# Expert loop of a mixture-of-experts step: combination products, gate transposes and gather placed between weight units, and a reordered last stage

### Which function is being tuned?

```python
def expert_block(args):
    tok, e = args
    gu = h[tok] @ w_gate_up[e] + b_gate_up[e]      # 1024 -> 2048
    return clamped_swiglu(gu) @ w_down[e] + b_down[e]
y = lax.map(expert_block, ...)                     # 32 experts
y = y * slot_w[:, None]
moe = jnp.zeros_like(h).at[slot_tok].add(y)        # combination, back to rows
x = x + gate * moe                                 # gated residual
out = rms_norm(x, g_final)
```

### What was edited?

The combination products of an expert are issued behind units 0, 1 and 2 of the next one, the gate transposes behind unit 4, and the gather for the next expert between units 9 and 10. VectorE adds the rows of expert i-1 at the start of block i. Some PSUM banks change places (`MORE`, and `YX` for the extra rows of a big block). Behind the last expert the gating of the sums so far stands between the two halves of the swish, the root is taken with its bias on ScalarE, so VectorE adds nothing between square and root, the table of the root is asked for earlier by an extra root, and the preparation of an overflow block is done only if there is one. The core of the diff:

```diff
-    GU, XG, YB, GT, MORE, AT = (6, 7), 0, 5, 3, (4, 1), 4
+    GU, XG, YB, GT, MORE, AT, YX = (6, 7), 0, 5, 3, (5, 4), 4, 1
...
         expert_block(NE - 1)
+        nc.scalar.activation(stat[:, 64:65], stat[:, 65:66], ACT.Sqrt)
...
-            a.wait_ge(S["fin_ready"], 2 * t + 1)
-            nc.scalar.activation(stat[:, 59 + t:60 + t], stat[:, 56 + t:57 + t], ACT.Sqrt).then_inc(S["fin_root"], 1)
-            a.wait_ge(S["fin_ready"], 2 * t + 2)
+            a.wait_ge(S["fin_ss"], t + 1)
+            nc.scalar.activation(stat[:, 59 + t:60 + t], stat[:, 56 + t:57 + t], ACT.Sqrt, bias=stat[:, 65:66]).then_inc(S["fin_root"], 1)
+        for t in range(NT):
+            a.wait_ge(S["fin_ready"], t + 1)
...
         def expert_block(i):      # VectorE
+            add_rows(i - 1)
             half(i, 0)
             half(i, 1)
             prepare(i + 1)
             turn_x(i + 1)
-            add_rows(i)
...
+        add_rows(LAST - 1)
         half(LAST, 0)
-        half(LAST, 1)
-        prepare(LAST + 1)
         v.wait_ge(S["z_added"], LAST * NT)
         for t in range(NT):
             last = nc.vector.tensor_tensor(acc[:, t, :], acc[:, t, :], gate_f[:, t // 2, :], ALU.mult)
         step(last)
+        half(LAST, 1)
         for t in range(NT):
             last = nc.vector.tensor_tensor(x[:, t, :], x[:, t, :], acc[:, t, :], ALU.add)
...
         for t in range(NT):
-            v.wait_ge(S["fin_ss"], t + 1)
-            nc.vector.tensor_scalar(stat[:, 56 + t:57 + t], stat[:, 56 + t:57 + t], EPS, None, ALU.add).then_inc(S["fin_ready"], 1)
             v.wait_ge(S["fin_root"], t + 1)
...
-        def combine(i, more=False):
-
-            for t in range(NT):
-                if t == 2:
-                    pe.wait_ge(S["z_added"], i * NT + 1)
...
+        def combine(i, t, more=None):
+
+            if t == 0:
+                pe.wait_ge(S["head_done"], i + 1)
+                pe.wait_ge(S["y_copied"], i + 1)
+                if more is not None:
+                    pe.wait_ge(S["more_slots_ready"], more + 1)
+                    pe.wait_ge(S["more_copied"], more + 1)
+            elif t == 2:
+                pe.wait_ge(S["z_added"], i * NT + 1)
...
+        def gather_next(i):
+
+            pe.wait_ge(S["block_ready"], i + 2)
+            gather((0, 1), ps[:, XG, :]).then_inc(S["gathered"], 1)
...
+        def expert_block(i, before=True, more=None, following=True):
 
             pe.wait_ge(S["block_ready"], i + 1)
             bias_products((0, 1))
-            pe.wait_ge(S["z_added"], i * NT)
-            turn_gates(gate_of).then_inc(S["slots_turned"], 1)
...
             pe.wait_ge(S["xT_ready"], i + 1)
             for n in range(8):
                 unit_here_moe(i, n)
                 gate_up_products(i, n).then_inc(S["unit_used"], 1)
...
+                if before and n < NT:
+                    combine(i - 1, n, more)
+                elif n == 4:
+                    pe.wait_ge(S["z_added"], i * NT)
+                    turn_gates(gate_of).then_inc(S["slots_turned"], 1)
+            down_units(i, (8, 9))
+            if following:
+                gather_next(i)
+            down_units(i, (10, 11))
...
         def big_block(i, b):
...
-            pe.wait_ge(S["z_added"], i * NT)
-            bias_products((2,))
-            turn_gates(gate_of).then_inc(S["slots_turned"], 1)
+            pe.wait_ge(S["y_copied"], i)
+            bias_products((2,), (0,))
             for n in range(8):
+                if n == 4:
+                    pe.wait_ge(S["z_added"], i * NT)
+                    bias_products((2,), (1,))
...
-                if n == 5:
+                if n < NT:
+                    combine(i - 1, n)
+                elif n == 4:
+                    turn_gates(gate_of).then_inc(S["slots_turned"], 1)
+                elif n == 6:
...
             for n in range(8, MOE_UNITS):
+                if n == 10:
+                    gather_next(i)
```

More of the change, by code:

```diff
@@ L902, in more_rows_out @@
         def more_rows_out(n):
-            nc.scalar.copy(y_more[:, :], ps[:, XG, :]).then_inc(S["more_copied"], 1)
+            nc.scalar.copy(y_more[:, :], ps[:, YX, :]).then_inc(S["more_copied"], 1)
         def first_block(i):
@@ L915, in expert_block @@
         def expert_block(i):
+            swish(i, 0)
             slots_out(i)
-            swish(i, 0)
             swish(i, 1)
@@ L921, in big_block @@
         def big_block(i, n):
-            slots_out(i)
             swish(i, 0)
             swish(n, 0, "more_")
+            slots_out(i)
             more_slots_out(n)
@@ L1241, in _ @@
         nc.vector.tensor_scalar(known[:, 0:NE], hot_e[:, 0:NE], own_id, None, ALU.mult).then_inc(S["order_hot"], 1)
+        nc.vector.memset(stat[:, 65:66], EPS)
         def turn_x(i):
@@ L1375, in big_block @@
             turn_x(i + 1)
-            add_rows(i)
-        first_block(0)
+        first_block(FIRST)
         for lo, hi, n in fori_runs():
@@ L1404, in _ @@
         with v.If(n_ovf > 0):
-            turn_x(NE)
+            prepare(LAST + 1)
+            turn_x(LAST + 1)
             with v.Fori(NE, n_ovf + NE) as i:
@@ L1416, in _ @@
         for t in range(NT):
-            v.wait_ge(S["fin_ss"], t + 1)
-            nc.vector.tensor_scalar(stat[:, 56 + t:57 + t], stat[:, 56 + t:57 + t], EPS, None, ALU.add).then_inc(S["fin_ready"], 1)
             v.wait_ge(S["fin_root"], t + 1)
-            step(nc.vector.reciprocal(stat[:, 48:49], stat[:, 59 + t:60 + t]))
-            nc.vector.scalar_tensor_tensor(x[:, t, :], x[:, t, :], stat[:, 48:49], gfin, ALU.mult, ALU.mult).then_inc(
+            step(nc.vector.reciprocal(stat[:, 62 + t:63 + t], stat[:, 59 + t:60 + t]))
+            nc.vector.scalar_tensor_tensor(x[:, t, :], x[:, t, :], stat[:, 62 + t:63 + t], gfin, ALU.mult, ALU.mult).then_inc(
                 S["fin_ready"], 1)
@@ L1749, in _, with bias_products @@
         bias_gu = bias_parts[:, 0:2 * D].rearrange("p (f q n) -> p f q n", f=2, q=4)
-        def bias_products(groups):
-            for f in range(2):
+        def bias_products(groups, halves=(0, 1)):
+            for f in halves:
                 for g in groups:
@@ L1811, in more_down_products @@
             return ins
-        def combine(i, more=False):
-            for t in range(NT):
-                if t == 2:
-                    pe.wait_ge(S["z_added"], i * NT + 1)
+        def combine(i, t, more=None):
[7 more added lines that the diff above has]
+                pe.wait_ge(S["z_added"], i * NT + 1)
+            for c in range(2):
+                r = slice(64 * c, 64 * c + 64)
+                ins = nc.tensor.matmul(ps[:, Z[t][c], :], gate_slots[r, t * P:(t + 1) * P], y_blk[r, :], start=True, stop=more is None)
+            if more is not None:
@@ L1818, in combine @@
                 for c in range(2):
                     r = slice(64 * c, 64 * c + 64)
[L1820 to L1826, removed]
@@ L1827, in combine, with unit_here_moe, down_units @@
-                ins.then_inc(S["z_done"], 1)
-        def head(i):
+                    ins = nc.tensor.matmul(ps[:, Z[t][c], :], more_slots[r, t * P:(t + 1) * P], y_more[r, :], start=False, stop=True)
+            ins.then_inc(S["z_done"], 1)
+        def unit_here_moe(i, n):
+            pe.wait_ge(moe_sem(n), moe_full(i, n))
+        def gather_next(i):
+            pe.wait_ge(S["block_ready"], i + 2)
+            gather((0, 1), ps[:, XG, :]).then_inc(S["gathered"], 1)
+        def down_units(i, units, after=None):
+            for n in units:
+                if n in (8, 10):
+                    pe.wait_ge(S["actT_ready"], i * 2 + (n - 8) // 2 + 1)
+                unit_here_moe(i, n)
+                down_products(n, ps[:, YB, :]).then_inc(S["unit_used"], 1)
@@ L1831, in head @@
+        def expert_block(i, before=True, more=None, following=True):
             pe.wait_ge(S["block_ready"], i + 1)
             bias_products((0, 1))
-            pe.wait_ge(S["z_added"], i * NT)
-            turn_gates(gate_of).then_inc(S["slots_turned"], 1)
-        def unit_here_moe(i, n):
-            pe.wait_ge(moe_sem(n), moe_full(i, n))
-        def finish(i):
-            pe.wait_ge(S["block_ready"], i + 2)
-            gather((0, 1), ps[:, XG, :]).then_inc(S["gathered"], 1)
-            pe.wait_ge(S["head_done"], i + 1)
-            pe.wait_ge(S["y_copied"], i + 1)
-            combine(i)
@@ L1847, in expert_block @@
-        def expert_block(i):
-            head(i)
             pe.wait_ge(S["xT_ready"], i + 1)
@@ L1897, in first_block @@
             pe.wait_ge(S["v_emptied"], n_all["v"])
[L1898 to L1902, removed]
+            down_units(i, (8, 9))
             pe.wait_ge(S["base_emptied"], NT)
-            finish(i)
+            gather_next(i)
+            down_units(i, (10, 11))
         def big_block(i, b):
@@ L1928, in big_block @@
                     pe.wait_ge(S["actT_ready"], i * 2 + (n - 8) // 2 + 1)
+                    pe.wait_ge(S["more_actT_ready"], b * 2 + (n - 8) // 2 + 1)
```

(18 more changed lines are left out.)

### What did one profiled run look like?

The page is one execution under the profiler, slowest core; times in us unless marked ns, Lnnn a source line. Parts: engine busy times, 40 slices in busy tenths (PEclk is TensorE's granted clock), DMA queues, the critical chain, the costliest instruction groups (busy, mean ns, idle before and its releaser), DMA issues.

```text
span 1338.6 us, 35288 instructions
## 1 busy us (share of the span) xinstructions
PE 1231.3 (92%) x15244; PEld 671.4 (50%) x15244; DVE 466.6 (35%) x1101; ACT 178.2 (13%) x463; POOL 72.6 (5%) x120
## 2 busy tenths in 40 slices
PE   4798899996999999999999999999999999999994
PEld 1695666783444454444444444444444444444441
DVE  0112355345332332333342342333333233233236
ACT  1123444303100000000001000000000000000001
POOL 2006112240000000000000000000000000000000
PEclk9799899996999999999999999999999999999997
DMA  9845287551989997999999899999899999979991
GB/s 321 317 122 190 78 292 260 182 192 48 354 356 423 422 421 320 419 422 422 422 423 418 334 422 421 422 422 420 331 422 422 422 421 422 420 328 422 422 385 49
DMA packets 77781, 459.44 MB, mean 343 GB/s; under 512 B 9124, under 2 KB 10804, under 8 KB 27712
## 3 DMA queue, kind: packets, MB, share of 16 engines
q1 hardware_dynamic: 69552, 437.98, 80.7%
q0 software_dynamic: 5072, 13.60, 3.2%
q10 hardware_dynamic: 3088, 6.84, 1.5%
HBM read 456.11 MB, written 3.19 MB: 343 GB/s over the span
## 4 chain that ended last, share of the span: by engine, by line
PE 85%; DVE 8%; issue 1%; ACT 1%; DMA 1%; ACTq 0%; DVEq 0%
PE ps L1784 35%; PE ps L1799 16%; PE ps L1766 7%; PE ps L1821 5%; DVE acc L1346 5%; PE ps L1499 5%; PE ps L1712 3%; PE ps L1461 3%; PE ps L1668 1%; PE ps L1444 1%; PE ps L1810 1%; PE ps L1596 1%; PE ps L1539 1%; PE ps L1826 1%; DMA hm<-in_uq_w 1%
## 5 line engine op out<-in xcount | busy, mean ns | idle before, releaser
L1784 PE MATMUL ps<-ring,xT 128*32 128x256 f32 x6528 | 359.7, 380 | 0.8 <-DVE xT L1246 0.8
L1784 PEld LDWEIGHTS ps<-ring,xT 128*32 128x32 f32 x6528 | 208.1, 110 | 142.1 <-issue 6.9
L1799 PE MATMUL ps<-more_ring,aT 128*32 128x512 f32 x2048 | 227.8, 592 | 0.0
L1325 DVE TENSOR_SCALAR glu<-ps 128x256 f32<-128x256 f32 x72 | 29.2, 405 | 415.2 <-PE ps L1784 415.2
L1799 PEld LDWEIGHTS ps<-more_ring,aT 128*32 128x32 f32 x2048 | 66.5, 110 | 139.6 <-issue 133.8
L1784 PE MATMUL ps<-more_ring,xT 128*32 128x256 f32 x2176 | 123.6, 379 | 0.0
L1346 DVE TENSOR_TENSOR acc<-acc,ps 128x1024 f32<-128x1024 f32 x93 | 111.1, 1219 | 20.2 <-PE ps L1821 8.8
L1821 PE MATMUL ps<-y_blk,gate_slots 64*128 64x512 f32 x384 | 100.8, 626 | 15.9 <-DVE acc L1346 12.6
L1766 PE MATMUL ps<-hq,token_of 128*32 128x256 f32 x1632 | 97.0, 386 | 5.3 <-ACT y_more L904 5.1
L1784 PEld LDWEIGHTS ps<-more_ring,xT 128*32 128x32 f32 x2176 | 70.0, 110 | 47.3 <-issue 1.6
L1246 DVE STREAM_TRANSPOSE xT<-ps 128x512 f32<-128x512 f32 x32 | 22.9, 717 | 191.2 <-PE ps L1766 191.2
(11 more groups left out here) (293 smaller groups left out, 897.0 us busy)
## 6 DMA issues: line engine op xcount, KB each, us to landing
ring<-in_moe_w SPq DMA_DIRECT2D x192, 1024.0 KB, 10.6
more_ring<-in_moe_w SPq DMA_DIRECT2D x192, 1024.0 KB, 14.7
ring<-in_ada_w SPq DMA_DIRECT2D x24, 1024.0 KB, 7.4
ring<-in_in_w SPq DMA_DIRECT2D x6, 960.0 KB, 13.6
latT<-in_cache_lat_t POOLq DMA_DIRECT2D x8, 512.0 KB, 4.0
lat<-in_cache_lat POOLq DMA_DIRECT2D x8, 512.0 KB, 4.8
ring<-in_out_w SPq DMA_DIRECT2D x4, 1024.0 KB, 6.5
x<-in_x_in ACTq DMA_DIRECT2D x3, 512.0 KB, 14.1
```

Source lines behind the costliest of these rows:

```text
L1325: nc.vector.tensor_scalar(glu[:, f, g], out[:, :, 0:P], 7.0, None, ALU.min).then_inc(S[more + "glu_ready"], 1)
L1784: ins = nc.tensor.matmul(out.rearrange("p (a n) -> p a n", a=8), xT[:, g, 2 * j + k, :], w[:, k, :, q, :], start=False, stop=(j == 3 and k ...
L1799: ins = nc.tensor.matmul(out[q * SUB:(q + 1) * SUB, :], a_of(kt0 + k, g), w[:, k, c, :], start=(n == 8 and k == 0), stop=(n == 11 and k == 1))
```

### How long did it take before?

| | before |
|---|---|
| time, median of 3 runs | 1339.33 us (1339.19 to 1339.57) |
| the profiled execution: its time / its span | 1340.41 / 1338.6 us |
| PE busy | 1231.3 us, 92% of the span |
| DVE busy | 466.6 us, 35% |
| ACT busy | 178.2 us, 13% |
| DMA | 459.44 MB, mean 343 GB/s |
| chain that ended last | PE 85%, DVE 8% |
| mean granted TensorE clock | 0.974 of full |

### What was predicted before the run?

TensorE was taken to pace the expert loop, with the weight stream close behind and the limit after the change. 40 us from the loop and about 7 us at the end gave 1339.3 - 47 = 1292 us, range 1285 to 1303.

### Faster or slower?

Run time went down by 1.1%.

| | before | after |
|---|---|---|
| median, beside each other | 1339.26 us | 1324.49 us (1324.15 to 1324.94) |
| ratio | | 0.9894, 95% interval 0.9882 to 0.9907 |
| the profiled execution's span | 1338.6 us | 1323.0 us |
| PE busy | 1231.3 us | 1246.1 us |
| plain expert, copy of rows to copy of rows | 28.79 us | 28.57 us |

Faster by 14.8 us; 47 us were forecast. About half of the gain lies behind the last expert. The expert loop, where 40 us were expected, got only 6.6 us shorter: from the first block's gates to the last copy of rows it takes 954.6 us, where it took 961.3. Ahead of those gates the two profiled executions already differ by 2.2 us (they come at 351.36 instead of 353.56 us), where the kernels are alike; that is no effect of the change.

The account below looks back on a forecast made before the run.

Parts of the forecast that it names:

- The step that failed: Expert loop: two residual adds leave TensorE's chain of waits, some 1.7 us less an expert after 0.3 and 0.4 us deducted.
- At the big experts: Blocks of big experts in the expert loop: taking the two adds off the chain saves about 3 us at each.
- The stream as the new limit: Expert loop: weight stream becomes the limit, loses its pauses (4 x 7.3 = 29 us), ends near 1273 instead of 1302 us.
- the first step: Expert loop: adds off the chain, some 1.7 us an expert; TensorE needs about 816 instead of 866 us from the fourth.
- the second one: Weight stream in the expert loop: without its four pauses it ends 29 us earlier, and the last row copy follows at 1275.
- The last stage: Behind the last expert: earlier sums and roots without a VectorE step between them take about 7 us off 20.7 us.
- The rival: Expert loop: moved products meet new waits of 3 us an expert, loop grows by 15 us, 1347 us; slower given 0.03.

### Why was the prediction wrong?

**The main cause.** The change took two residual adds (2 x 1.23 us) and about 0.12 us between pieces off the path of each plain expert, and put nearly the same time back on it: 28.79 us became 28.57. Of what came back, about 1.4 us are work of TensorE that had run under the adds (a combination product and the bias products), about 0.45 us the changes between kinds of products, and 0.6 us a new wait of the gather. The chain of the kernel before, one plain expert (start us, us, what; L1784 and L1799 are the units, L1766 the gather, L1821 the combination products, L1461 the gate transposes):

```profile
644.39 13.95 PE ps L1784 x256
658.34 6.87 PE ps L1799 x64
665.21 2.59 PE ps L1766 x48
667.80 1.08 PE ps L1821 x4
...
668.91 1.23 DVE acc L1346
...
670.18 1.15 PE ps L1821 x4
...
671.36 1.23 DVE acc L1346
...
672.64 0.55 PE ps L1461 x3
```

The balance, from the chains of the two kernels:

| a plain expert, us | before | after | difference |
|---|---|---|---|
| adds, and time between the pieces around them | 2.58 | 0 | -2.58 |
| combination products on the path | 1.08 + 1.15 | 3 x 1.06 | +0.95 |
| bias products | under an add | 0.44 | +0.44 |
| gate and up units | 13.95 | 14.40 | +0.45 |
| down units, with the wait ahead of the gather | 6.87 | 7.27 | +0.40 |
| gather | 2.59 | 2.80 | +0.21 |
| gate transposes | 0.55 | 0.48 | -0.07 |
| sum | | | -0.20 |

**The step that failed** is the one that took some 1.7 us off each expert. It read the adds' lengths in the chain of waits as time in which TensorE did nothing, less 0.3 us for the bias products and 0.4 us for a wait of the gather.

- TensorE was not idle under the first add: it did the second combination product. When that product was made to wait for the add as well, in the kernel before, an expert took 1.13 us longer and the kernel 1374.05 us instead of 1339.0. The chain names the add alone, since the add ended last; the product beneath it has no line of its own there. TensorE's real idle time around the adds was 0.47 + 0.77 us in the timeline, and that was about all there was to win by moving products.
- The moved products cost more than their work, which the forecast put at nothing. Between two units a product takes 1.06 us instead of 0.86 and the unit behind it 1.86 instead of 1.73. That is 0.33 us for each place where one stands alone. With two products behind one unit the changed kernel took 1316.5 us, 8.0 us less.
- The wait of the gather was seen beforehand (0.4 us) but costs 0.65 us an expert, since a gather behind a wait does not overlap the end of the unit ahead of it and so takes 2.80 us of the chain instead of 2.59. With the gather one unit later, where the gates are ready, the changed kernel took 1307.3 us, 17.2 us less. This one wait cost more than the 6.6 us that the changed loop won.

**At the big experts** about 3 us each were forecast. The pair of a big block and the one behind it went from 72.56 to 72.06 us, 0.5 us less: the big block became 0.47 us longer and the one behind it 0.97 us shorter. No run takes this apart.

**The stream as the new limit.** The prediction let the loop fall on the weight stream, without its pauses, and end at 1292 us. That limit is real: with the combination products cut to 32 columns the pauses went, TensorE waited for units, and the kernel took 1296.5 us. There the stream ended near 1275 us and the last rows were copied at 1277.5, close to the 1273 and 1275 us of the forecast. But the limit comes to bear only when TensorE is fast enough, and the changed TensorE was not: the stream still paused (386 GB/s over 72 us around a big expert against 422 in full flow, 6.1 us idle where it had been 7.3). The wrong size of the first step thus cost the second one most of its 29 us: some 5 us of the pauses went, and the stream ended at 1292 instead of 1302 us.

**The last stage** was right: about 7 us were forecast, and the time from the last copy of rows to the end of the span went from 23.8 to 17.0 us. The first gated sum starts 2.0 us behind the copy instead of 3.9, since the sums of the experts before are done by then; the other 4.9 us lie in the squares and roots, which no longer wait for VectorE's norm of the tile before. With the new last stage alone in the kernel before, an expert still took 28.79 us, and the kernel took 1330.85 us, 6.6 us less by the ratio.

**The rival** with new waits on the other side was right about where a wait would be (the gather, for VectorE) and far too high in its price: 3 us an expert, where 0.65 was measured. A wait of the gates for the adds does not show in the changed kernel's trace.

### What carries over to other kernels?

The length of a wait in the chain is not the idle time of the engine that waits: look in the timeline at what the engine does under it, and count as won only the idle time. What is moved from under a wait to a place of its own costs its full time there, and on TensorE something more for each change between kinds of products (0.33 us here); so keep such pieces together, and put a piece that depends on another engine one unit later rather than at the first place where it might fit (17.2 us here).

### What was unexpected of the hardware?

- A wait of TensorE cost more than its length: 0.41 us in the chain, 0.65 us an expert in the time. The products behind a wait lose the 0.19 us by which they would overlap the end of those ahead.
- A change between products of different weight shapes costs overlap in the same way: 0.07 us is left of 0.2 us, on the way there and on the way back.
- The root placed early to bring in its table did not keep it: the timeline of the changed kernel has three table loads of 1.28 us behind the last copy (at the early root, at the first square, at the first root), the one before has one. The branch for overflow blocks lies between the early root and the squares; that it is the reason is not shown, as no run leaves it out. Nothing was lost or won by it: the three loads end by 1312.92 us, and VectorE is at its sums until 1315.23 us and takes the first root only behind them.
